# Column weights split earlier, a reordered post-norm, an out projection in two passes, and expert weights in longer runs

### Which function is being tuned?

```python
# end of the second layer of first_block, then the first projection of second_block
f = (silu(gu[..., :D_FF]) * gu[..., D_FF:]) @ w_down[1]
x = x + rms_norm(f, g_ffn_post[1])
h = rmsnorm(x, mix_norm_g);  cols = h @ w_in           # "columns" in the kernel
...
# end of the mixing part of second_block
merged = gate_rw * (y_rw @ w_branch_rw) + gate_mla * (y_mla @ w_branch_mla)
x = x + merged @ w_out                                   # out projection
h2 = rmsnorm(x, ffn_norm_g)                              # and the router on h2
# every expert e on the tokens routed to it (top 2 of 32 experts)
gt, up = split(xblk @ w_gu[e]);  y = (silu(gt) * up) @ w_down[e]
x = x + sum of the two gated y of each token;  out = rmsnorm(x, final_norm_g)
```

### What was edited?

Five edits. (1) `v_post_step` with tag `("dn", 1)` and tile 3: the sum stands ahead of the first move of tile 2. (2) `p_down`: tile 2 is turned between the column blocks 12 and 13 in place of after both. (3) `ZTAKE`: the split of `ZJ[2]` stands ahead of the four blocks' moves. (4) `p_out`, first half: PE makes pieces 0 to 6 of all four tiles, waiting for each piece as it comes, and then piece 7 of all four; four banks stay open. (5) Expert weights: partition `p` gets contraction rows `p * 8` to `p * 8 + 7` (16 KB in a run) and `p * 2`, `p * 2 + 1` (8 KB). To match, the transposes read every eighth, and for the second product every second, column of their data, and `fg` becomes a small tile with the same order, loaded by one more DMA.

```diff
@@ v_post_step
-            if i:
+            if i and not (late and i == 3):
                 v_post_out(e, tag, i - 1, 0)
             if i < NT:
                 e.wait_ge(*g_pow[(*tag, i)])
                 e.scalar_tensor_tensor(X[:, i], z["o"](i), RS[:, c], X[:, i], ALU.mult, ALU.add).then_inc(
                     *v_post.up(*tag, "sum", i))
+            if late and i == 3:
+                v_post_out(e, tag, i - 1, 0)
             if i:
                 v_post_out(e, tag, i - 1, 1)
@@ p_down
-                for c in (12, 13):
+                for c, i in ((12, 2), (13, 3)):
                     p_column_first(e, c, slice(0, 256))
-                for i in (2, 3):
                     p_post_turn(e, tag, i, sideb)
@@
-        ZTAKE = (0, 2, 2, 4)
+        ZTAKE = (0, 0, 2, 4)
@@ p_out
-                if h == 0:
-                    e.wait_ge(*a_half["m", 7])
-                for i in range(NT):
-                    bk = bank(e, ("ou", h, i), v_ou, ("x", h, i))
-                    for k in range(8):
+                for i, ks in [(i, ks) for ks in ((range(7), (7,)) if h == 0 else (range(8),)) for i in range(NT)]:
+                    bk = held("ou", h, i) if ks[0] else bank(e, ("ou", h, i), v_ou, ("x", h, i))
+                    for k in ks:
+                        if h == 0 and i == 0:
+                            e.wait_ge(*a_half["m", k])
                         t = mm3(e, bk, [k3(a)[:, k, i * P:(i + 1) * P] for a in (MH[1], ML[1])],
                                 [k3(a)[:, k, :] for a in wv], k == 0, k == 7)
-                    t.then_inc(*p_ou.up("ou", h, i))
+                    if ks[-1] == 7:
+                        t.then_inc(*p_ou.up("ou", h, i))
@@ expert_weights
-                return w[expert_of(n, x)].rearrange("(k p) n -> p k n", p=P)
+                return w[expert_of(n, x)].rearrange("(p k) n -> p k n", p=P)
@@ p_expert_x
-                    t = tr(e, bk[:, k * P:(k + 1) * P], xg[:, (4 * hf + k) * P:(4 * hf + k + 1) * P])
+                    t = tr(e, bk[:, k * P:(k + 1) * P], xg.rearrange("p (q k) -> p k q", k=8)[:, 4 * hf + k, :])
@@ p_expert_down
-                t = tr(e, bk[:, k * P:(k + 1) * P], a[:, k * P:(k + 1) * P])
+                t = tr(e, bk[:, k * P:(k + 1) * P], a.rearrange("p (q k) -> p k q", k=2)[:, k, :])
@@ sync
+            e.dma_start(fg, I["ffn_norm_g_2"][0].rearrange("(p k) -> p k", k=8)).then_inc(*d_small.up("all"))
```

More of the change, by code:

```diff
@@ L208, in build @@
         rw = small(288).rearrange("p (k n) -> p k n", n=36)
-        posi, nhalf, nsink = small(4), small(8), small(12)
+        posi, nhalf, nsink, fg = small(4), small(8), small(12), small(8)
         eps6 = 1e-6
@@ L2527, in build @@
         Wgu, Wdn = I["moe_w_gu_2"][0], I["moe_w_down_2"][0]
-        fg = gcol("ffn_norm_g_2")
         HALF = (slice(0, 64), slice(64, 128))
@@ L2534, in expert_weights @@
             if n < 16:
-                return w[expert_of(n, x)].rearrange("(k p) n -> p k n", p=P)
+                return w[expert_of(n, x)].rearrange("(p k) n -> p k n", p=P)
             j = n - 16 + 8 * x
             r = e.value_load(ebi[0:1, j:j + 1].bitcast(I32), min_val=0, max_val=31)
-            return w[bass.ds(r, 1), :, :].rearrange("o (k p) n -> p (o k) n", p=P)
+            return w[bass.ds(r, 1), :, :].rearrange("o (p k) n -> p (o k) n", p=P)
         def s_gate_up(e, u):
```

### What did one profiled run look like?

One profiled execution on the slowest core, in us unless ns is written; L12 is line 12 of the kernel. 1 busy time (PEld: TensorE's weight loads), 2 busy tenths in 40 slices (PEclk: granted clock), 3 DMA queues, 4 the chain that ended last, 5 costly groups with the idle time before them and its releaser, 6 DMA issues. The chain is left out here.

```text
span 2244.2 us, 29507 instructions
## 1 busy us (share of the span) xinstructions
PE 2014.3 (90%) x12312; PEld 1447.6 (65%) x12312; DVE 1083.4 (48%) x1963; ACT 643.2 (29%) x1205; POOL 99.7 (4%) x119
## 2 busy tenths in 40 slices
PE   8989999999999899999999988877999999677773
PEld 4665688888854674888888766666667878323331
DVE  5375554546245764644463556565367554411113
ACT  3264222224121662222232233242155221000001
POOL 0000000000000000000000000111000000011102
PEclk9999999999999999999999989999999999689896
DMA  8200264423123000323231221000111334699994
GB/s 279 75 1 1 76 225 150 150 79 109 66 103 121 1 1 19 120 88 107 82 113 66 95 83 50 2 3 13 49 57 38 97 116 167 232 389 393 383 377 179
DMA packets 147158, 266.86 MB, mean 119 GB/s; under 512 B 8871, under 2 KB 71694, under 8 KB 146702
## 3 DMA queue, kind: packets, MB, share of 16 engines
q1 hardware_dynamic: 140686, 250.24, 31.5%
q0 software_dynamic: 5760, 12.59, 1.6%
q10 hardware_dynamic: 576, 2.10, 0.2%
HBM read 258.61 MB, written 27.26 MB: 127 GB/s over the span
## 5 line engine op out<-in xcount | busy, mean ns | idle before, releaser
L236 PE MATMUL ps<-arena 64*64 64x64 f32 (+10 forms) x6256 | 792.7, 349 | 126.4 <-DMA arena<-in_moe_w_gu 47.8
L236 PEld LDWEIGHTS ps<-arena 64*64 64x64 f32 (+3 forms) x6256 | 432.5, 152 | 451.9 <-issue 334.0
L395 DVE TENSOR_SCALAR arena<-arena 128x1024 int32<-128x1024 int32 (+1 forms) x225 | 150.5, 669 | 121.6 <-PE ps L242 83.7
L246 PE MATMUL ps<-arena 128*128 128x128 f32 (+3 forms) x1182 | 161.1, 282 | 49.3 <-DVE arena L916 16.3
L246 PEld LDWEIGHTS ps<-arena 128*128 128x128 f32 (+3 forms) x1182 | 132.5, 143 | 96.8 <-issue 47.9
L240 PE MATMUL ps<-HTr,WH1r 128*128 128x512 f32 (+1 forms) x448 | 169.2, 378 | 2.4 <-ACT WH1r L402 1.2
L240 PE MATMUL ps<-HTr,WH0r 128*128 128x512 f32 (+1 forms) x448 | 169.0, 377 | 1.2 <-ACT T16r L1104 1.2
L402 ACT ACTIVATE WH0r<-arena 128x1024 fp32r<-128x1024 f32 x86 | 91.5, 1064 | 194.8 <-DVE slot2r L398 83.3
L242 PE MATMUL ps<-T16r,WH0r 128*128 128x512 f32 (+1 forms) x384 | 144.1, 375 | 0.0
L242 PE MATMUL ps<-T16r,WH1r 128*128 128x512 f32 (+1 forms) x384 | 144.0, 375 | 0.0
L402 ACT ACTIVATE WH1r<-arena 128x1024 fp32r<-128x1024 f32 x82 | 87.2, 1063 | 187.6 <-DVE slot0r L398 99.5
(11 more groups left out here) (520 smaller groups left out, 3032.0 us busy)
## 6 DMA issues: line engine op xcount, KB each, us to landing
arena<-in_moe_w_gu SPq DMA_DIRECT2D x32, 2048.0 KB, 17.6
arena<-in_w_gate_up SPq DMA_DIRECT2D x44, 1024.0 KB, 7.5
arena<-in_moe_w_down SPq DMA_DIRECT2D x32, 1024.0 KB, 15.6
arena<-in_w_down SPq DMA_DIRECT2D x8, 2048.0 KB, 7.9
arena<-in_w_in SPq DMA_DIRECT2D x7, 2048.0 KB, 8.1
arena<-in_w_in SPq DMA_DIRECT2D x9, 1024.0 KB, 5.4
arena<-in_w_o SPq DMA_DIRECT2D x4, 2048.0 KB, 7.8
arena<-in_w_down SPq DMA_DIRECT2D x4, 1536.0 KB, 6.5
```

The lines of the kernel that those rows point to most:

```text
L236: return e.matmul(o, l, r, start=start, stop=stop, skip_group_check=True)
L246: return e.transpose(o, i, ident[0:n, 0:n])
L395: e.tensor_scalar(h.bitcast(I32), raw.bitcast(I32), -4096, None, ALU.bitwise_and).then_inc(*v_half.up(*name, "mask"))
```

### How long did it take before?

| | |
|---|---|
| median of three runs | 2246.08 us |
| the profiled execution's own time | 2246.07 us |
| its span, first to last instruction | 2244.2 us |
| mean granted TensorE clock | 0.961 of 2.4 GHz |
| PE busy | 2014.3 us, 90% |
| DVE, ACT, POOL busy | 48%, 29%, 4% |
| moved by DMA | 266.86 MB |

### What did the forecast say?

PE was taken to bound the kernel until the router, the DMA engines from 1962 us on. Parts 1 and 2, 3, 4 and 5 sum as 15.4 + 7.4 + 15.9 - 2.2 = 36.5 us, giving 2209.6 us, range 2200 to 2222.

### What happened to the run time?

Run time went down by 1.6%.

| kernel | time, median (range) | ratio to before, 95% interval |
|---|---|---|
| before | 2244.97 us (2242.2 to 2248.2) | |
| changed | 2208.76 us (2205.68 to 2210.16) | 0.9836 [0.9818, 0.9854] |

The changed kernel is 36.2 us faster. Its profiled execution took 2207.66 us with a span of 2205.8, against 2246.07 and 2244.2 before: 38.4 us between the two traces. To see where they went, both timelines are cut at the same instructions. The timeline of the kernel before (start, us, engine, line, operation, [idle before <- releaser]) gives the cuts that were not shown above, on PE the turn of tile 1, the wait that ends the columns, the router's wait, the first down product and the last gate-up wait, and on DVE the mean of tile 3.

A forecast was written before the change was run, and what follows sets the result against it.

The forecast's parts named there:

- Part 1: Last tile's norm, sum ahead of the move and turn between columns: next group starts 4.5 us earlier, ends 3.6 and 6.7.
- Part 2: Column weights split ahead of the moves: PE's wait of 7.98 us goes, plus 2.9 us of half clock behind it.
- Part 3: Out projection's first half in two passes: 4.49 us wait and 2.9 us half clock go, 7.4 us gained.
- Part 4: Longer runs of expert weights: the stream goes at 429 GB/s and takes 15.9 us less.
- PE's wait for gate-up weights about halved: Predicted sign amid the experts, beside a stream rate of 420 GB/s or more; expert weights cost 47.8 us in 13 waits.
- Part 5: Strided transposes at the expert stream's opening: 24 weight loads, 0.09 us more each, 2.2 us lost; ends 0 and 10.
- The gathers: They share the DMA engines and may land later behind 16 KB runs, at 0 to 2 us; taken as 0.
- (a): Rival: bytes bind, not runs; 16 KB runs go at 410 GB/s, part 4 gives 8, time 2217.5 us; chance 0.12.
- (b): Rival: runs are not longer on the wire, access still cut at 2 KB; part 4 gives 0, 2225.5 us; chance 0.08.
- (c): Rival: the column weights' split stays late, as its load or DVE is late; 8.0 + 2.9 return, 2220.5 us; chance 0.05.
- (d): Rival: strided transpose loads cost four times, 10 us in place of 2.2, time 2217.4 us; chance 0.05.
- (e): Rival: 16 KB runs from 16 places in lock step slow the stream; at 345 GB/s, 2256.6 us; chance 0.04.

The follow-up runs named there:

- SP's new order: The changed kernel with SP issuing the gate-up loads of units 5 to 8 ahead of the down loads that wait for a down product: 2191.71 us, 0.9756.
- the kernel with no other step: The changed kernel with gate-up runs of 4 KB instead of 16 KB, transposes stepping by 2 elements instead of 8: 2214.07 us, 0.985.

### Why the prediction held, and where it did not

**Part 1** was right in size (4.67 for 4.5) and, with both edits in place, in its course: the sum behind the root, moves without a wait, and "normed" 4.15 us behind its mean for some 4. It did not see which edit carries the gain. It let the sum's place on DVE win the 3.6 us and put PE's new place for the turn down as "at no cost". Alone, the sum's place gave 1.77 and the turn's 4.39. The move's 3.82 us are a wait for PE, so what removes them is PE turning earlier; moving the sum past the move only sends that wait behind the sum.

**Part 2** was right in each term: no wait on `WH1r`, 10.93 for 10.9 alone. Parts 1 and 2 alone sum to 5.47 + 10.93 = 16.4 at the end of the columns, together they gave 15.6 to 15.7. The 0.8 between is the half clock that part 1 alone shortens behind the wait, and that part 2 removes with the wait.

**Part 3** was right: 7.20 for 7.4, the first half 22.2 us as worked out, no bank and no add in the way.

**Part 4** was right in size, 14.5 to 15.0 for 15.9, in part by luck. The row of 429 GB/s stood for long runs with nothing between them; amid the experts it was 411 to 416, and over 420 only with SP's new order. The forecast's rates gained too much, 15.9 us on the weights alone. At the measured 393 and 416 GB/s the weights would gain 210.7 - 199.0 = 11.7 us. But the gathers and the stores of the results move in the same stream, so the whole 234.1 us of the stage shrink, by 12.9 at these rates. The last 2 us are not placed. Two statements fell. "PE's wait for gate-up weights about halved" did not follow from the part's own sum: 47.8 less 15.9 is 31.9, and 35.4 was measured. And the stream was taken as bound by the DMA engines from its first issue on, though the earlier trace rows had PE's first down product release the down load on which SP stood: which loads stood behind it was not asked. That cost no part of the forecast, as the hole is in both kernels, but it hid some 14 us that were to be had (17 between the medians).

**Part 5** was mis-sized: -2.2 predicted, -0.6 in the two traces, -0.4 over all kernels. Of the 24 loads 16 are slower by 52 ns, not 90, the other eight not at all, and about half of what is left shows in the stage. The largest load of the list, 231 ns, was no measure of a stride: in that trace the loads of 231 ns are contiguous ones at a granted clock of 0.50. The cacheline rule ("SBUF — State Buffer" of the Trainium skill, Door 1) agrees in that a step of 8 costs (193 ns against 141). It would let a step of two, with two elements to a line, go at full speed; the kernel with no other step shows 209 ns, more than the step of 8.

The gathers were taken at 0 and were: only the first one releases PE, in 5.7 us (5.88 before), though those amid the stream land later.

**The sum.** The trace gained 38.4 us for 36.5, with the errors of part 4 (-0.9) and part 5 (+1.6) and 1.2 in the tail that no edit explains (0.9 of it is the last up product, 8.79 us for 9.65). The medians gained 36.2, so 2208.8 stands against 2209.6; that they agree to 1 us, where a total is uncertain by 2, is luck. Of the rivals, (a) fell by the gain of the stream, 15.0 us where it gives 8, and by the 424 GB/s of SP's new order; (b) by the packets, 5292 in 100 us where there were 17025; (c) by the timeline; (d) by the loads' 193 ns; and (e) by a stream that became faster.

### What carries over to other kernels?

Cut both traces at the same instructions and compare stage by stage: here a total scatters by more than the smaller edits are worth, while the stages of the norm, the columns and the out projection repeated within 0.2 us in the changed form, and within 0.7 in the old one. Where an instruction waits, ask which engine ends the wait, and move the work on that one. In a stream of loads issued by one queue, list for each load what it waits for, and issue in the order in which those events come: that was worth 11.5 to 13.9 us in the stream, nearly as much as making each load faster (14.5 to 16.7).

### What did the runs show of the hardware?

- With gate-up loads in runs of 2, 4, 8 and 16 KB the DMA engines moved 389 to 391, 403, 410 and 411 to 414 GB/s from 1965 to 2140 us, gathers and down loads included, and 422 with 16 KB and SP's new order. The end of the kernel no longer came earlier beyond 8 KB.
- Gathers that share the DMA engines with the loads land later as the runs grow: a median of 7.7, 9.1, 10.9 and 14.8 us. "DMA: Bandwidth & Descriptors" of the Trainium skill (Queues, rings and completion order) says that an engine takes turns between queues a packet at a time; longer packets in the other queue fit that, but no run took the cause apart. Here only the first gather was on the path.
- At a granted clock of 1.00 a transposing weight load of 128 columns in steps (of 8, 4 or 2 elements) took a median of 193 to 213 ns against 141 contiguous; at 0.50 it took 226 to 231 ns either way. In the stream nothing of it showed.
